# A q/k/v projection contracted in four quarters, with conditioning units mixed in between

## The edit

The q/k/v projection contracts in four quarters of four blocks. In each quarter all 18 chunks are computed over 4 x 128 rows; a unit now holds four blocks by 256 columns, two chunks (X and Y). Quarter 0 is copied into a new SBUF tile `qacc` by ScalarE, quarters 1 and 2 are added to it by VectorE, quarter 3 is added into `stage`, from where the turns go on as before. A quarter needs only its four blocks of h, and for these only the scale and the shift tile of the quarter; tiles come in the order 4, 0, 5, 1, 6, 2, 7, 3. The first two are computed ahead of quarter 0; the six others are mixed into quarters 0 to 2, two units before each pair of chunks. h is formed for the quarter in `hp`, with low parts computed from hp + shift. `qk` is copied by ScalarE. x is loaded by ScalarE's queue at the very start. The ring of four whi/wlo buffers holds up to unit 93. GpSimd issues table stores between bias rows, and the sample keys wait for chunk 8. All loops up to the attention are unrolled.

```diff
+ADA_TILE = (4, 0, 5, 1, 6, 2, 7, 3)
+def n_ada(q, j):
+    return j if q == 0 else 16 + 25 * (q - 1) + 3 * (j // 2) + j % 2
+def n_w(q, i):
+    return 91 + i if q == 3 else 16 + 25 * q + (3 * i + 2 if i < 8 else 24)
...  SyncE
+        for j in range(16):
+            front_ada(0, j)
+        for q in range(QTR):
+            for i in range(9):
+                if q < 3 and i < 8:
+                    front_ada(q + 1, 2 * i)
+                    front_ada(q + 1, 2 * i + 1)
+                slab(Unit(0, 0, 0, n_w(q, i)), w_in, QK4 * q, i * 256, k=QK4, width=256)
...  GpSimd
+        gp.wait_ge(x_out, 17)
         gp.dma_start(d_x, xT.rearrange("p k t -> p (k t)")).then_inc(xT_st, 16)
         gp.wait_ge(bias_st, 16)
+        for n in range(2, N_ADA):
+            gp.wait_ge(mod_tr, n + 1)
+            mod_bias_row(ADA_TILE[n])
+            if n - 2 < HG:
+                h = n - 2
+                gp.dma_start(d_table[h], ...)
...
         gp.wait_ge(q_st, 16)
+        gp.wait_ge(nat_out, 8 + 2)
         sample_keys(0)
...  ScalarE
+        for b in range(NB):
+            act.dma_start(xN[:, b, :], a["x_prompt"][0, b * P:(b + 1) * P, :]).then_inc(xa_in if b < 2 else xb_in, 16)
+        for n in range(11):
+            front_hi(n)
+        ada_row(0, 7)
...      bias rows, front_hi(11), front_hi(12), squares((0, 1)), 13, 14, squares((2, 3)), roots, 15, 16, rb
+        front_hi(17)
+        front_hi(18)
+        ada_row(1, 15)
+        h_high(0)
+        for q in range(3):
+            for i in range(9):
+                n = n_w(q, i)
+                if i < 8:
+                    front_hi(n + 1)
+                    front_hi(n + 2)
+                    if i % 4 == 3:
+                        ada_row(2 * q + 2 + i // 4, n - 1)
+                front_hi(n + 3)
+                if q == 0:
+                    gather_quarter(i, 0)
+                if i == 7:
+                    h_high(q + 1)
+                if q == 0:
+                    gather_quarter(i, 1)
...  VectorE
+        def add_quarter(q, i, x):
+            dve.wait_ge(...)          # the chunk's last matmul
+            dst = qacc[:, ACC_SLOT[2 * i + x], :]
+            step(dve.tensor_tensor(half(dst, 0), half(dst, 0), PAIR[x][:, 0, 0:HALF], ALU.add))
+            dve.tensor_tensor(half(dst, 1), half(dst, 1), PAIR[x][:, 1, 0:HALF], ALU.add).then_inc(free[x], 1)
+        for q in range(3):
+            for i in range(9):
+                n = n_w(q, i)
+                if i < 8:
+                    front_lo(n + 1)
+                    front_lo(n + 2)
+                front_lo(n + 3)
+                if q:
+                    add_quarter(q, i, 0)
+                if i == 3:
+                    ada_columns(2 * q + 2)
+                    h_scale(q + 1)
+                if 3 <= i < 7:
+                    h_part(q + 1, i - 3)
+                if i == 6:
+                    h_samples(q + 1)
+                if i == 7:
+                    ada_columns(2 * q + 3)
+                    h_shift(q + 1)
+                if i == 8:
+                    h_low(q + 1, 3, 5)
+                if q:
+                    add_quarter(q, i, 1)
+                if i == 7:
+                    h_low(q + 1, 0, 3)
+        for i in range(9):
+            last_quarter(i, 0)
+            if i:
+                natural(2 * i - 1)
+            last_quarter(i, 1)
+            natural(2 * i)
+            if i:
+                lo(Unit(0, 0, 0, n_w(3, i) + 2))
...  TensorE, behind conditioning units 0 to 15, the parameters, x and rb
+        for q in range(QTR):
+            for i in range(9):
+                if q < 3 and i < 8:
+                    front_ada(q + 1, 2 * i)
+                    front_ada(q + 1, 2 * i + 1)
+                quarter_chunk(q, i, 0)
+                if q < 3 and i % 4 == 3:
+                    turn_mods(2 * q + 2 + i // 4)
+                if q == 3 and i:
+                    turn(2 * i - 1)
+                quarter_chunk(q, i, 1)
+                if q == 3:
+                    turn(2 * i)
```

More of the change, by code:

```diff
@@ L124, in __init__ @@
         first = base == U_M and isinstance(it, int) and l < 18
-        self.ring = SPLIT[(base < U_QKV or base >= U_M) and not first]
+        self.ring = SPLIT[base + l < RING2_FROM if base < U_PC else base >= U_M and not first]
         self.spl = (base + l) % self.ring
@@ L546, in lead, with front_hi, ada_row @@
             hi(Unit(base, per, it, l + 2))
+        for b in range(NB):
+            act.dma_start(xN[:, b, :], a["x_prompt"][0, b * P:(b + 1) * P, :]).then_inc(xa_in if b < 2 else xb_in, 16)
+        act.dma_start(xs, a["x_sample"].rearrange("b t n -> (b t) n")).then_inc(xb_in, 16)
         act.wait_ge(c_in, 48)
         nc.scalar.activation(csig, cc, ACT.Sigmoid).then_inc(silu, 1)
[L550 to L559, removed]
+        def front_hi(n):
+            hi(Unit(0, 0, 0, n), first=n < 4)
+        def ada_row(n, last):
+            act.wait_ge(w_used, Unit(0, 0, 0, last).used)
+            act.wait_ge(mod_tr, n + 1)
+            nc.scalar.copy(mod_rows[0:18, :], BA[0:18, :]).then_inc(mod_row, 1)
         def squares(blocks):
@@ L565, in squares, with h_high @@
                 act.wait_ge(ssq_done, b + 1)
-        tiles(0)
-        tiles(1)
+        def h_high(q):
+            act.wait_ge(h_pre, 5 * q + 5)
+            nc.scalar.copy(hH[:, 4 * q:4 * q + 4, SA], hp[:, :, SA]).then_inc(h_hi, 1)
+            for k in range(QK4):
+                nc.scalar.activation(hH[:, 4 * q + k, PR], hp[:, k, PR], ACT.Identity, bias=mods[:, 4 * q + k, 0:1]).then_inc(h_hi, 1)
+        for n in range(11):
+            front_hi(n)
+        ada_row(0, 7)
         for i, (g, n0, n1) in enumerate(BIAS_MM):
@@ new lines, in vector_program @@
+        for k in range(QK4):
+            h_part(0, k)
+        h_samples(0)
+        front_lo(17)
+        ada_columns(1)
+        h_shift(0)
+        front_lo(18)
+        h_low(0, 0, 5)
+        def add_quarter(q, i, x):
+            if x:
+                dve.wait_ge(w_used, Unit(0, 0, 0, n_w(q, i)).used)
+            else:
+                dve.wait_ge(x_mm, 9 * q + i + 1)
+            dst = qacc[:, ACC_SLOT[2 * i + x], :]
+            step(dve.tensor_tensor(half(dst, 0), half(dst, 0), PAIR[x][:, 0, 0:HALF], ALU.add))
+            dve.tensor_tensor(half(dst, 1), half(dst, 1), PAIR[x][:, 1, 0:HALF], ALU.add).then_inc(free[x], 1)
@@ new lines, in last_quarter @@
+        def last_quarter(i, x):
+            c = 2 * i + x
+            if x:
+                dve.wait_ge(w_used, Unit(0, 0, 0, n_w(3, i)).used)
+            else:
+                dve.wait_ge(x_mm, 3 * 9 + i + 1)
+            dve.wait_ge(nat_tr, c + 1)
+            if c < 2 * QCH + 2:
+                dve.wait_ge(qk_out, c + 1)
+            src = qacc[:, ACC_SLOT[c], :]
+            step(dve.tensor_tensor(half(stage[:, x, :], 0), half(src, 0), PAIR[x][:, 0, 0:HALF], ALU.add))
+            dve.tensor_tensor(half(stage[:, x, :], 1), half(src, 1), PAIR[x][:, 1, 0:HALF], ALU.add).then_inc(free[x], 1)
@@ L1403, in tensor_program, with front_ada @@
         pe.wait_ge(k_in, 16)
-        def tiles(part):
-            with pe.Fori(ADA_PARTS[part], ADA_PARTS[part + 1]) as it:
-                for l in range(8):
-                    ada_unit(Unit(U_ADA, 8, it, l), it, l)
-                turn_mods(it)
+        def front_ada(q, j):
+            ada_unit(Unit(0, 0, 0, n_ada(q, j)), 2 * q + j // 8, j % 8)
         def x_columns(n0, n1):
@@ L1421, in x_columns @@
                 m.then_inc(x_tr, 1)
-        tiles(0)
+        for j in range(8):
+            front_ada(0, j)
         pe.wait_ge(row_in, 16 * 6)
@@ new lines, in tensor_program @@
+        for q in range(QTR):
+            for i in range(9):
+                if q < 3 and i < 8:
[9 more added lines that the diff above has]
+                    turn(2 * i)
+        turn(3 * QCH - 1)
```

273 lines of the change are left out of this document (142 added, 131 removed).

## What the kernel has to compute

```python
mod = (silu(c) @ w_ada + b_ada).reshape(nb, 6, 1, 2048)      # c: 1 + 8 rows, w_ada: 2048 x 12288
h = rms_norm(x, norm_g[0]) * (1 + mod[:, 1]) + mod[:, 0]
q, k, v, p, gb, gc, hc, gl = jnp.split(h @ w_in, SPLITS, axis=-1)   # q, k, v: 768 columns each
```

## Baseline

| | us |
|---|---|
| three runs, median | 3362.07 |
| three runs, lowest to highest | 3360.31 to 3364.65 |
| profiled execution, span first to last instruction | 3358.2 |
| TensorE busy | 3202.9 (95%) |
| VectorE busy | 1530.5 (46%) |
| ScalarE busy | 1052.4 (31%) |
| DMA, mean over the span | 120 GB/s |

### Its profile

One profiled execution on the slowest core, in us unless ns is written; L12 is line 12 of the kernel. 1 busy time (PEld: TensorE's weight loads), 2 busy tenths in 40 slices (PEclk: granted clock), 3 DMA queues, 4 the chain that ended last, 5 costly groups with the idle time before them and its releaser, 6 DMA issues.

```text
span 3358.2 us, 62863 instructions
## 1 busy us (share of the span) xinstructions
PE 3202.9 (95%) x25170; PEld 3034.8 (90%) x25170; DVE 1530.5 (46%) x2291; ACT 1052.4 (31%) x1474; POOL 112.8 (3%) x211
## 2 busy tenths in 40 slices
PE   5799999989999999999989999999999999999998
PEld 2389998868999999999979999999999999999997
DVE  4742344464444444444365444444443444444445
ACT  4632222223333333333243232322323222232223
POOL 1001001010000000000000000000000000000000
PEclk7899999999999999999999999999999999999998
DMA  7764323244555555554322333233332323323233
GB/s 250 224 198 124 115 79 111 63 125 134 161 164 152 163 163 153 163 163 155 92 88 76 96 96 89 84 95 90 89 92 88 95 84 101 90 79 99 83 95 127
DMA packets 521716, 402.17 MB, mean 120 GB/s; under 512 B 15910, under 2 KB 462570, under 8 KB 520692
## 3 DMA queue, kind: packets, MB, share of 16 engines
q1 hardware_dynamic: 509298, 356.77, 35.6%
q0 software_dynamic: 12240, 42.65, 3.6%
HBM read 383.65 MB, written 20.24 MB: 120 GB/s over the span
## 4 chain that ended last, share of the span: by engine, by line
PE 90%; DVE 4%; issue 2%; DMA 2%; ACT 1%; DVEq 0%; ACTq 0%; SPq 0%
PE X L1348 12%; PE X L1349 12%; PE X L1350 12%; PE Y L1348 11%; PE Y L1349 11%; PE Y L1350 10%; PE BA L1384 4%; DMA raw<-in_w_ada 1%; PE BA L1348 1%; PE BT L1350 1%; PE BO L1350 1%; PE BA L1350 1%; PE BA L1349 1%; PE BT L1349 1%; PE BS L1348 1%
## 5 line engine op out<-in xcount | busy, mean ns | idle before, releaser
L797 DVE TENSOR_TENSOR wlo<-raw,whi 128x1024 fp32r<-128x1024 f32 x684 | 818.3, 1220 | 701.6 <-ACT whi L542 692.3
L1348 PE MATMUL X<-hH,whi 128*128 128x260 f32 x3232 | 932.6, 289 | 31.0 <-issue 15.8
L542 ACT CAST whi<-raw 128x1024 fp32r<-128x1024 f32 x684 | 692.6, 1050 | 848.1 <-PE X L1350 304.8
L1349 PE MATMUL X<-hL,whi 128*128 128x260 f32 x3232 | 921.3, 285 | 0.0
L1350 PE MATMUL X<-hH,wlo 128*128 128x260 f32 x3232 | 920.1, 285 | 0.0
L1348 PE MATMUL Y<-hH,whi 128*128 128x260 f32 x2720 | 772.3, 284 | 0.0
L1349 PE MATMUL Y<-hL,whi 128*128 128x260 f32 x2720 | 768.7, 283 | 0.0
L1350 PE MATMUL Y<-hH,wlo 128*128 128x260 f32 x2720 | 767.8, 282 | 0.0
L1348 PEld LDWEIGHTS X<-hH,whi 128*128 128x128 f32 x3232 | 616.8, 191 | 47.4 <-issue 27.5
L1349 PEld LDWEIGHTS X<-hL,whi 128*128 128x128 f32 x3232 | 617.1, 191 | 1.9
L1350 PEld LDWEIGHTS X<-hH,wlo 128*128 128x128 f32 x3232 | 617.3, 191 | 0.0
(11 more groups left out here) (394 smaller groups left out, 3919.8 us busy)
## 6 DMA issues: line engine op xcount, KB each, us to landing
raw<-in_w_ada SPq DMA_DIRECT2D x192, 512.0 KB, 4.3
raw<-in_w_up SPq DMA_DIRECT2D x176, 512.0 KB, 4.0
raw<-in_w_in SPq DMA_DIRECT2D x164, 512.0 KB, 3.9
raw<-in_w_down SPq DMA_DIRECT2D x88, 512.0 KB, 3.5
raw<-in_w_o SPq DMA_DIRECT2D x32, 512.0 KB, 4.2
k_s<-in_cache_kv_w POOLq DMA_DIRECT2D x48, 128.0 KB, 3.9
d_x<-xT POOLq DMA_DIRECT2D x1, 4160.0 KB, 14.6
xR<-d_x POOLq DMA_DIRECT2D x1, 4160.0 KB, 15.2
```

The source lines that it names most:

```text
L542: nc.scalar.copy(whi[u.spl], raw[:, u.raw, :]).then_inc(w_hi, 1)
L797: dve.tensor_tensor(wlo[u.spl], raw[:, u.raw, :], whi[u.spl], ALU.subtract).then_inc(w_lo, 1)
L1348: pe.matmul(ps, h, xh, start=first, stop=False)
L1349: pe.matmul(ps, h, xl, start=False, stop=False)
```

## Forecast, written ahead of the run

TensorE's instruction stream bounds the kernel, with gaps where conditioning is fed too slowly. Start 82.3 and dense part 258.7 end at 341, plus 3 is 344 against 396.8: 52.8 less, span 3305.4, time 3309, range 3285 to 3334.

## Measured

Faster: a run takes 1.6% less time than it did.

The changed kernel takes 3307.43 us (median of four runs, 3305.24 to 3309.33) against 3362.07 for the three runs before (with a fourth, 3363.70, their median is 3362.89): a ratio of 0.9837, 95% interval 0.9823 to 0.9851. Forecast were 3309 and a range of 3285 to 3334. Run again on another chip it took 3311.02, ratio 0.9860 (0.9844 to 0.9876). The profiled execution has a span of 3305.8 us, 52.4 less than before, and a time of 3307.38.

A forecast was written before the change was run, and what follows sets the result against it.

The forecast's parts named there:

- The 82.3 of the forecast: End of the start: TensorE runs dense from 82.3 us, with 1716 of 1728 q/k/v matmuls left; bounds 60 and 94.
- The 3.9 us around the span: Whole kernel: median 3362.07 less profiled span 3358.2, added to the predicted span to give the time.
- the late bound of 39.7: Start: latest conversion of slab 10, from 27.6 before plus 1.05 plus 11 us for x.
- The middle: Start: slab 10's conversion taken at 34 us, between about 29 at the earliest and 39.7.
- The 3 us for DMA: Mixed q/k/v quarters: 3 us charged for feeding, with table and x stores beside slabs in quarter 0; bounds 0 and 15.
- Some 8 us to spare: End of q/k/v: k stores, issued in 3.9 us and landing in 4.6, finish some 8 us before they are needed.
- Bytes decide the start: Rival on the start: bytes, not order, set it; dense from 60, 22 us earlier, no stall, 3284; chance 0.08.
- Fed too slowly: Rival on the mixed quarters: about 1.2 us lost in each of 27 iterations, 32 us, 3341; chance 0.15.
- stores late: Rival at the end of q/k/v: k stores or tables some 10 us late hold the attention, 3319; chance 0.10.
- waits in series: Rival on quarters 1 and 2: PSUM pairs wait for splits and adds, 3.7 us an iteration, 67 us, 3376; chance 0.05.
- the last rival: Rival on the mixed quarters: clock falls to half through 216 us, 216 us more, 3525; chance 0.02.
- The last sign of being wrong: After 400 us: the forecast is wrong if a stretch there has another length than before.

The follow-up runs named there:

- e5: Changed kernel with all 64 conditioning slabs ahead of the four quarters, so only the mixing is undone: 3365.79 us, ratio 1.0006 to the kernel before.
- e6: Changed kernel with each add of quarters 1 and 2 accompanied by two more into stage, unread there: 3311.98 us, ratio 0.9846.
- e7: Kernel before with only the five x loads moved to the start of ScalarE's program: 3363.96 us, ratio 0.9995.
- e1: Changed kernel with the x loads back on GpSimd, behind the second modulation bias row: 3301.56 us, ratio 0.9816 to the kernel before.
- e12: Changed kernel run once more, unedited, on another chip: 3311.02 us, ratio 0.9860 to the kernel before.
- e4: Changed kernel with bias products in the first tile's gaps and x issued in two parts behind slabs 3 and 7: 3299.42 us, ratio 0.9819.
- e2: Changed kernel, x still early, with the bias products one by one ahead of slabs 2 to 7: 3312.98 us, ratio 0.9852.
- e10: e9 with all squares of x and the roots ahead of the conversions of slabs 13 to 16: 3304.80 us, ratio 0.9839 to the kernel before.
- e11: Changed kernel with bias products in the first tile's gaps and x loaded by GpSimd behind that tile's transposing matmuls: 3302.20 us, ratio 0.9831.
- e3: Changed kernel with ScalarE issuing x blocks 0 and 1 behind slab 3's conversion, the rest behind slab 7's: 3306.98 us, ratio 0.9840.
- e9: Changed kernel with bias products in the first tile's gaps and all of x issued behind slab 7's conversion: 3300.62 us, ratio 0.9824.

## Afterwards

### Why the prediction was right, step by step

**Right in mechanism.** The time came from mixing a stage that lacked bandwidth into one that had it to spare (e5), the adds (e6) cost nothing that the marks show, and the early x has no share in the gain (e7; by e1 it costs 12 us). The first q/k/v matmul was forecast near 79 and came at 82.93. The 82.3 of the forecast is the time at which twelve q/k/v matmuls are done; that was at 85.3. The first query matmul was forecast near 349 and came at 352.05.

**The number is closer than the terms, and that is luck.** The marks are some 3 us late: 3.0 at the start, 0.3 in the dense part, 0.5 given back at the end. The rest of the kernel, taken as unchanged, was 2.4 us shorter in this profile, within the 10 us by which it varies, so the span came out at 3305.8 for 3305.4. The 3.9 us around the span, from the median of one set of runs and the span of another execution, are not what lies around a span: it is 1.6 in the profiled execution of the changed kernel, and 1.9 to 2.5 in the runs of the kernel before that were taken beside e1 to e12. With the marks alone the span would have been missed by some 3 us, still well inside the range.

**The start: two errors that partly cancel.**
- Slab 10 was put at 34 and came at 39.28 (converted by 40.3), at the late bound of 39.7: the term that was mis-sized most. The middle was a poor choice: the earlier trace rows already showed what x does to slabs in flight, and here it met the first slab of all.
- All that hangs on slab 10 followed. The bias matmuls came at 42.92 for 36.6, with their 7.8 us as forecast. The timeline of TensorE:

```profile
42.92 1.44 PE L1570 MATMUL BS<-onehot_s,relb 33*4 33x385 f32 x2 [0.19 <-DVE st_pool L941]
...
54.08 0.63 PE L1550 MATMUL X<-ident,xN 128*128 128x128 f32 x4
...
71.32 2.08 PE L1588 MATMUL X<-diag,ones 128*128 128x128 f32 x8 [4.08 <-DVE diag L958]
```

- The sixteen groups of x transposes were priced from rows at the low clock, 6.2 us for eight. The first eight took 3.8: bias products, slabs 8 and 9 and x follow each other without a gap, and the granted clock, 0.52 from 40 to 50 us, was 0.79 from 50 to 60. With slabs 10 and 11 also at the full clock, the second eight ended at 66.2 for 64: some 4 of the 6 us were given back.
- The diagonals were forecast for 66 to 67 and TensorE waited for them until 71.32, because ScalarE's second pair of squares began at 60.04 and not 57, behind two conversions, and VectorE's split of slab 15, which stands ahead of the diagonals, waited until 68.88 for a conversion that stands behind the roots. With it the clock fell again, to 0.66 from 70 to 80. rb was done at 75.0 for 70, the modulation at 80.5 for 76.5.

**The dense part.** 264.4 us from 82.93 to the end of the last turn but one at 347.3, the same mark as 396.8 before. By the prediction's prices, 258.7 and 1.4 for the 12 matmuls that were still to do, 260.1, and 3 charged for DMA. The 4.3 us above 260.1 split into 0.9 in the first chunk, where the first twelve matmuls took 2.36 us for 1.43 while they waited for hL, and 3.4 of small excess over all four quarters: an iteration takes 7.61 (7.6 forecast), a quarter 68.9 (68.3), an iteration of the last quarter 6.86 (6.8). The 3 us for DMA were charged for the wrong thing, and that another excess is of that size is luck again: the store of x (issued 67.32, landed 13.5 later) and the tables keep DMA at 0.91 and 0.97 of its time from 70 to 90 us, but TensorE's only wait in the waits view from 82.9 to 343.5 us is this one, and its weight loads waited 1.0 us for wlo and 0.7 for hL there:

```profile
PE X L1482 <- DVE hL L932: 0.6, 1, 0.6
```

VectorE's adds, by the groups of the same stretch (busy, mean ns, idle before and releaser), cost what the neighbouring row of before gave, 425 ns, and VectorE waits for TensorE there, not the reverse:

```profile
L978 DVE TENSOR_TENSOR qacc<-qacc,Y 128x260 f32<-128x260 f32 x18 | 7.7, 426 | 30.4 <-PE Y L1484 30.4
```

**The end.** Some 8 us to spare were forecast for the k stores. The last is issued at 335.06, lands before 339, and the memset of q2 is at 350.4, so it was about 11. The last turn waits 0.31 us instead of 1.69 for its staging tile. From the end of q/k/v to the first query matmul it is 4.7 us for the 5.2 assumed.

**The rivals.** "Bytes decide the start" (dense from 60) did not come, for the reason given against it, the counted order; e4 shows that 12 of those 23 us can be had by reordering. "Fed too slowly", "stores late" and "waits in series" had 32, 10 and 67 us to show; the whole excess over the stage is 4.3. The clock stayed at 1.00 in the mixed quarters. They took 205.8 us (82.93 to 288.73) and by the forecast's own prices some 202, so the 216 us of the last rival is a slip; so is the 0.06 for "slower", as its two rivals have 0.05 and 0.02. The last sign of being wrong, another length after 400 us, was set too strictly: unedited, that part varies by 10 us.

The Trainium skill (TensorE: Matmul & The Clock Gate, HAM oscillation) advises, for a thin matmul whose loop waits for a transfer at each contraction tile, to do all contraction tiles of an output tile first. This kernel shows neither for nor against it: the contraction is cut in four, but other work fills the order, TensorE waits 0.6 us in it, and the clock of the 260 us is 1.00.

**Still open.** Why the rest of the kernel varies by 10 us between executions. In the slower ones of four that were looked at (changed, e1, e4, e7) more windows of the FFN stage show a clock of 0.99; what starts that was not tried.

### What to carry to other kernels

Two neighbouring stages, one starved and one dense with bandwidth to spare, are worth merging even at the price of cutting a contraction and adding partial sums, if the adds fall on an engine that waits anyway: count one iteration engine by engine and see that the order leaves slack. Bring forward only what is needed soon: a large load "for free" at the start is paid by every transfer that it travels with. And read a start as a chain with two or three waits of nearly the same length: e2, e10 and e11 each removed one and met the next. Work that is moved forward, to fill a wait, pays where that wait has another cause: with the same bias products moved, e4 stands 8.5 us ahead of e3, and e11 11 us behind e1.

### What the runs showed of the hardware

- One transfer can nearly shut out another. With x (4.26 MB) issued by ScalarE at 1 us, slab 0, half a megabyte and issued at about the same time, could be converted at 17.66 instead of 6.45, and the condition's rows came at 8.36 instead of 4.30. The queues of the changed kernel from 0 to 80 us (packets, MB, share of 16 engines) show packets of 7.2 KB for x (q10) and 1.8 KB for SyncE's loads (q1):

```profile
q1 hardware_dynamic: 5729, 10.39, 40.4%
...
q10 hardware_dynamic: 592, 4.26, 15.9%
```

  The Trainium skill (DMA: Bandwidth & Descriptors, Queues, rings and completion order) says that an engine takes turns between its queues, a packet at a time. Larger packets would then get the larger part, which agrees with the direction of what is seen; no run here changed the packet size alone, and none shows that the profile's packets are those of the page.
- VectorE at 85% busy, beside ScalarE at 41% and DMA at 0.63, slowed none of its adds: 418 to 421 ns in e6, 419 to 426 in the changed kernel, 425 for an add of the same shape before.
- Two executions of the same instructions can differ in the clock level by a factor of two for some 10 us: from about 17 to 27 us the matmuls of a conditioning slab start 0.43 us apart in e9 and 0.23 in e10.
